# Sample tokens computed beside the prompt blocks instead of in a program of their own

**Profile.** How to read it: one execution, slowest core, us unless ns; L and a number is a source line. 1 busy time by engine, 2 the same in 40 slices (tenths; PEclk the granted TensorE clock), 3 DMA queues, 4 the chain that set the end, 5 groups by cost and what they waited for, 6 DMA issues and landing times. The chain is left out here.

```text
span 3533.8 us, 58177 instructions; the slowest of 8 cores (3509.5 to 3533.8 us)
## 1 busy us (share of the span) xinstructions
PE 2326.0 (66%) x19382; PEld 1828.9 (52%) x19382; DVE 1808.7 (51%) x3450; ACT 1327.2 (38%) x2914; POOL 241.9 (7%) x297
## 2 busy tenths in 40 slices
PE   2555577656786778677777858777785724367554
PEld 1433365545665557466655746665574622255322
DVE  0234755416666655656666566666656202444472
ACT  0234435313653454365345436544543202111131
POOL 1110001110000000000000000000000000112150
PEclk9776698876998989699888979888897966555565
DMA  7994379993634545373454537345453597233595
GB/s 126 198 199 83 57 221 206 191 223 115 211 120 153 187 140 191 123 230 108 153 186 149 185 127 235 98 148 186 161 171 120 196 89 252 73 119 136 194 314 202
DMA packets 281006, 581.19 MB, mean 164 GB/s; under 512 B 48128, under 2 KB 151952, under 8 KB 280688
## 3 DMA queue, kind: packets, MB, share of 16 engines
q1 hardware_dynamic: 151344, 429.60, 38.3%
q0 software_dynamic: 129376, 147.88, 20.8%
HBM read 551.39 MB, written 77.80 MB: 178 GB/s over the span
## 5 line engine op out<-in xcount | busy, mean ns | idle before, releaser
L375 PE MATMUL PS<-hnT_p,wslot 128*128 128x256 bf16 x7424 | 935.2, 287 | 161.4 <-DVE hnT_p L359 63.8
L375 PEld LDWEIGHTS PS<-hnT_p,wslot 128*128 128x128 bf16 x7424 | 746.0, 103 | 309.2 <-issue 185.0
L712 DVE SCALAR_TENSOR_TENSOR tmpA_p<-CIN_p,cw,tmpA_p 128x256 f32<-128x256 f32 x576 | 279.0, 484 | 62.8 <-DVE tmpA_p L712 1.8
L1479 PE MATMUL PS<-wslot,FA_p 128*128 128x256 bf16 x1408 | 170.9, 281 | 74.1 <-DMA wslot<-scr 37.5
L968 PE MATMUL PS<-WA_p,WB_p 128*128 128x128 bf16 (+1 forms) x512 | 119.9, 288 | 107.5 <-ACT WA_p L1073 77.1
L1479 PEld LDWEIGHTS PS<-wslot,FA_p 128*128 128x128 bf16 x1408 | 139.0, 101 | 97.8 <-issue 78.5
L1545 DVE TENSOR_TENSOR FA_p<-tmpA_p,PS 128x256 bf16<-128x256 f32 x176 | 73.3, 420 | 216.6 <-PE PS L375 147.5
L1531 DVE TENSOR_TENSOR XF_p<-XF_p,PS 128x256 f32<-128x256 f32 x128 | 53.6, 418 | 161.4 <-PE PS L1479 153.3
L709 DVE TENSOR_SCALAR tmpA_p<-CIN_p,cw 128x256 f32<-128x256 f32 x192 | 67.8, 353 | 130.1 <-ACT CIN_p L663 128.5
L384 PE MATMUL PS<-wslot,FA_p 128*128 128x256 bf16 x1024 | 125.7, 276 | 10.6 <-DMA wslot<-w_out 7.5
L968 PEld LDWEIGHTS PS<-WA_p,WB_p 128*128 128x128 bf16 x512 | 57.6, 113 | 140.3 <-issue 133.3
(11 more groups left out here) (392 smaller groups left out, 4836.3 us busy)
## 6 DMA issues: line engine op xcount, KB each, us to landing
wslot<-scr SPq DMA_DIRECT2D x692, 512.0 KB, 4.8
scr<-wslot SPq DMA_DIRECT2D x90, 512.0 KB, 7.6
wslot<-w_in POOLq DMA_DIRECT2D x36, 512.0 KB, 22.6
ARENA_s<-cmk POOLq DMA_DIRECT2D x16, 1024.0 KB, 7.1
ARENA_s<-cmv POOLq DMA_DIRECT2D x16, 1024.0 KB, 9.2
wslot<-scr SPq DMA_DIRECT2D x32, 384.0 KB, 5.8
XF_p<-xp POOLq DMA_DIRECT2D x8, 1024.0 KB, 5.2
ORX_p<-xp POOLq DMA_DIRECT2D x8, 1024.0 KB, 6.8
```

Of the source, the lines that this page charges most:

```text
L375: ins = E.e.matmul(pb(b, ntok), lhsT=wv(t, k, ncols, j * 128, 128), rhs=src[:, k * ntok:(k + 1) * ntok], start=(k == 0), stop=(k == nk - 1))
L712: E.e.scalar_tensor_tensor(out=CACC[r][:], in0=CIN[cc % 8][:, i:i + TB], scalar=cw[:, i * 24 + cc:i * 24 + cc + 1], in1=CACC[r][:], op0=AL ...
L1479: ins = E.e.matmul(pb(b, WC)[0:P.tw, :], lhsT=P.FA[:, kk * P.tb + tau * P.tw: kk * P.tb + (tau + 1) * P.tw], rhs=wv(tiles[g][1], k, WC, 0, ...
```

**Starting point.**

| | before |
|---|---|
| median of 3 runs (lowest, highest) | 3556.73 us (3552.86, 3558.01) |
| the profiled execution's own time | 3535.3 us |
| its span | 3533.8 us |
| TensorE busy | 2326.0 us (66%) |
| VectorE busy | 1808.7 us (51%) |
| ScalarE busy | 1327.2 us (38%) |
| moved by DMA | 581.19 MB, mean 164 GB/s |
| mean granted TensorE clock of the slowest core | 0.799 |

**Computes.**

```python
def layer(x, s_ret, s_gdn, conv_buf, mk, mv, ...):       # D_MODEL 1024, D_FF 2816
    h = rmsnorm(x, norm_mix_g)
    rq, rk, rv, rg, qkv, z, bb, aa, ga, gb = split(h @ w_in)
    o_r, s_ret = retention(rotary(rq), rotary(rk), rv, s_ret)      # S = gamma S + k^T v ; o = q S
    y_a = (silu(rg) * groupnorm(o_r)) @ w_branch_a
    q, k, v = split(silu(causal_conv(qkv, conv_buf)))
    o_g, s_gdn = gated_delta(l2norm(q), l2norm(k), v, beta, g, s_gdn)
    # S = e^g (I - beta k k^T) S + beta k v^T ; o = q S
    y_b = (rmsnorm(o_g) * silu(z)) @ w_branch_b
    x = x + (sigmoid(ga) * y_a + sigmoid(gb) * y_b) @ w_out
    x = x + cross_attn(rmsnorm(x), mk, mv)       # 4 heads of 256, 256 memory tokens
    x = x + swiglu(rmsnorm(x))
    return x, s_ret, s_gdn, conv_buf
# prompt: zero states, chunks of 64, memory keys and values from mem_prompt
# sample: given states (retention 4x128x256, delta 8x128x128, fp32) and cached keys and values
#         (256x1024 each, fp32) of every sequence; new states are outputs
```

**Modification.** One program takes the place of two. The sample's 16 tokens use each weight tile while it is there for a prompt block: `w_in` with block 0, `w_a`, `w_b`, `w_out` and `w_xq` with block 1, `w_xo` and the feed-forward with block 7. The sample's recurrences are cut into turns that stand where block 0 had no post stage; three of the six weight buffers hold sample operands meanwhile (the `ph` entries of the plan). The cached attention is spread over the `qkv` tiles of the projections of blocks 3 to 7, with its buffers in tiles of the prompt that are free at that time. The convolution works on channels as partitions, states are updated in place, and the queries of the attention go through DRAM and are broadcast by DMA.

```diff
 def weight_plan():
-    plan = full("w_xk") + full("w_xv") + full("w_xk") + proj + branch
+    plan = full("w_xk") + full("w_xv") + full("w_xk") + proj + [("ph", n, 0, 0, 0) for n in range(3)] + branch
     for _ in range(NBLK - 1):
         plan += proj + post + branch
-    return plan + post + proj + branch + post, len(proj), len(branch), len(post)
+    return plan + post, len(proj), len(branch), len(post)
...
         def slot_free(E, i):
-            if i >= NSLOT:
+            if i >= NSLOT and plan[i - NSLOT][0] == "ph":
+                E.wait_ge("s_u", NS - 1)
+            elif i >= NSLOT:
...
+        SEQS = {blk: list(range(*r)) for blk, r in ((3, (0, 4)), (4, (4, 7)), (5, (7, 10)), (6, (10, 13)), (7, (13, 16)))}
...
+        def pe_smix(E):
+            for s in range(NS + 2):
+                b = s - 1
+                if 0 <= b < NS:
+                    E.wait_ge("s_srb", b); E.wait_ge("s_fm", "qTr")
...
+                    E.wait_ge("s_r", b); E.wait_ge("s_kmg", b)
+                    bu = E.take(("sgu", b), 2, "s_sg", (b, GH - 1))
...
+                yield
+                b = s - 2
...
+                yield
+                b = s
+                if b < NS:
+                    E.wait_ge("s_kmr", b); E.wait_ge("pj", pj_key("rv", 768))
...
+                    E.wait_ge(f"s_gdn_in{b % 2}", b); E.wait_ge("s_l2", "ks")
...
+                yield
+                yield
+                yield
...
+        def io_cache(E, b):
+            if b:
+                E.wait_ge("s_red", (b - 1, 1))
+            E.e.dma_start(out=Kc..., in_=cmk[b]...).then_inc(*K.to("s_kc", b, 16))
+            for n in range(2):
+                E.e.dma_start(out=QB[n], in_=qmid[b:b + 1, n * 512:(n + 1) * 512].partition_broadcast(128))...
+            if b:
+                E.wait_ge("s_vcb", (b - 1, 3))
+            for n in range(4):
+                E.e.dma_start(out=Vc[n], in_=cmv[b]...).then_inc(*K.to("s_vc", (b, n), 16))
...
+        def dve_sscore(E, b):
+            E.wait_ge("s_q", (b, 1)); E.wait_ge("s_kc", b)
...
+        def at_tile(blk, o):
+            j, stage = divmod(o // WC, 3)
+            seqs = SEQS.get(blk, [])
+            return (seqs[j], stage) if j < len(seqs) else (None, None)
...
         def pe_proj(E, blk):
...
+                if blk == 0 and kind == "gb" and o == 0:
+                    pe_sprep(E)
...
+                if blk == 0:
+                    pe_sproj(E, kind, ncols, o, i, t)
+                if kind == "qkv":
+                    b, stage = at_tile(blk, o)
+                    if stage == 2:
+                        pe_soutput(E, b)
...
         def dve_proj(E, blk):
...
+                    if stage == 0:
+                        dve_sscore(E, b)
+                    if stage == 2:
+                        dve_soutput(E, b)
...
-        def pe_prompt(E):
+        rides = lambda blk: (QX if blk == S_NORM else None, QF if blk == LAST else None)     # S_NORM = 1
+        def pe_all(E):
             E.wait_ge("setup_dve", "all")
             pe_mem(E)
             pe_pre(E, 0)
+            pe_norm(E, QI, (SB, "in"))
+            E.wait_ge("norm_T", ((SB, "in"), 0))
             for blk in range(NBLK):
                 pe_proj(E, blk)
-                post = pe_post(E, P, blk - 1) if blk else iter(())
+                post = pe_post(E, P, blk - 1, *rides(blk - 1)) if blk else pe_smix(E)
                 for _ in range(LEAD):
                     next(post, None)
-                mixers(E, blk, pe_ret, pe_setup, pe_chain, pe_rec, pe_gn, pe_rn, post)
-                merge(pe_branches(E, P, blk))
+                mixers(E, blk, pe_ret, pe_setup, pe_chain, pe_rec, pe_gn, pe_rn, post, pe_snorm)
+                merge(pe_branches(E, P, blk, Q if blk == S_NORM else None))
                 if blk < LAST:
                     pe_pre(E, blk + 1)
-            merge(pe_post(E, P, LAST))
+            merge(pe_post(E, P, LAST, *rides(LAST)))
```

More of the change, by code:

```diff
@@ L444, in write_program @@
         tau_before = lambda blk, tau: (blk, tau - 1) if tau else (blk - 1, NT - 1)
         h4 = lambda ap: ap.rearrange("p (h a i) -> p h a i", a=2, i=128)
+        class Sample:
+            tb, nt, tw, t4 = NS, 1, NS, 4 * NS
+        Q = Sample
+        SB = "s"
+        fv = lambda t: t[:, :].bitcast(F32)
+        Q.hnT = sbt("shnT", [128, 8 * NS])
+        Q.RG, Q.Z, Q.GA, Q.GB = [sbt("s" + n, [128, 8 * NS]) for n in ("RG", "Z", "GA", "GB")]
+        SGATE = {"rg": Q.RG, "z": Q.Z, "ga": Q.GA, "gb": Q.GB}
@@ new lines, in write_program @@
+        QI, QX, QF = SampleIn, SampleX, SampleF
+        X = [T.xt(SB)(0) for T in (QI, QX, QF)]
+        PH = [plan.index(("ph", n, 0, 0, 0)) for n in range(3)]
+        QKk, BV, Rr = [fv(wslot[i % NSLOT])[0:NS, :] for i in PH]
+        SGin = [XF[:, 0:1024], XF[:, 1024:2048]]
+        SRin = [fv(FA)[:, 0:1024], fv(FA)[:, 1024:2048]]
+        KR, EGB, kTg = fv(FA)[0:NS, 2048:2560], fv(FA)[:, 2560:2688], fv(FA)[:, 2688:2816]
+        RV, KMr = fv(hnT2)[0:NS, :], fv(P.xn[0])[0:NS, :]
+        SGob, SRob = hnT[:, 0:1024], hnT[:, 1024:2048]
@@ new lines, in pe_sprep @@
+        def pe_sprep(E):
+            E.wait_ge("s_conv_in", 5)
+            for g in range(3):
+                b = E.take(("sh", g), 1, "s_conv", (g, 2, 0))
+                for c in range(8):
+                    ch = g * 8 + c
+                    ins = E.e.transpose(pb(b, 48, c * 48), SCst[ch // 4][:, (ch % 4) * 128:(ch % 4 + 1) * 128], ident_f[0:48, 0:48])
+                ins.then_inc(*K.to("s_tr", ("h", g)))
+            E.wait_ge("pj", pj_key("qkv", 2816))
+            b = E.take("sx", 1, "s_conv", (2, 3, 0))
+            for ch in range(24):
+                ins = E.e.transpose(pb(b, NS, ch * NS), PJq[ch // 4][:, (ch % 4) * 128:(ch % 4 + 1) * 128], ident_f[0:NS, 0:NS])
+            ins.then_inc(*K.to("s_tr", "x"))
+            E.wait_ge("s_rope", ("rq", 1, 3))
+            b = E.take(("st", "qTr"), 1, "s_fm", "qTr")
+            for h in range(RH):
+                ins = E.e.transpose(pb(b, NS, h * NS), QRh[h // 2][:, (h % 2) * 128:(h % 2 + 1) * 128], ident_f[0:NS, 0:NS])
+            ins.then_inc(*K.to("s_tr", "qTr"))
+            E.wait_ge("s_sq", 1)
+            b = E.take("ss", 1, "s_ln", 1)
+            for g in range(2):
+                ins = E.e.matmul(pb(b, 128, g * 128), lhsT=ones_f[:], rhs=SQs[g], start=True, stop=True)
+            ins.then_inc(*K.to("s_tr", "ss"))
+            E.wait_ge("s_dt", ("d", 1))
+            b = E.take("egb", 1, "s_l2", "ks")
+            for n in range(2):
+                E.e.matmul(pb(b, 128, n * 128), lhsT=ones_f[0:NS, :], rhs=EGd[n], start=True, stop=True).then_inc(*K.to("s_egm", n))
+            E.wait_ge("s_l2", "k")
+            b = E.take("skt", 2, "s_fm", "k")
+            for h in range(GH):
+                ins = E.e.transpose(PS[0:NS, b * 512 + h * 128: b * 512 + (h + 1) * 128], kTg[:, h * NS:(h + 1) * NS], ident_f[:, :])
+            ins.then_inc(*K.to("s_tr", "k"))
+            E.wait_ge("s_qkv", 2)
+            b = E.take("svt", 2, "s_dt", 4)
+            for h in range(GH):
+                ins = E.e.transpose(PS[0:NS, b * 512 + h * 128: b * 512 + (h + 1) * 128], QKVf[2][:, h * NS:(h + 1) * NS], ident_f[:, :])
+            ins.then_inc(*K.to("s_tr", "v"))
@@ new lines, in io_sconv, with io_sconv_out @@
+        def io_sconv(E):
+            for c in range(4, 6):
+                E.wait_ge("norm_tr", ((0, "in"), c - 4))
+                E.e.dma_start(out=SCst[c], in_=sconv[:, :, c * 512:(c + 1) * 512].rearrange("b i c -> (b i) c")).then_inc(*K.to("s_conv_in", c, 16))
+        def io_sconv_out(E):
+            E.wait_ge("pj", pj_key("qkv", 2816))
+            for c in range(6):
+                E.e.dma_start(out=scs[:, 2, c * 512:(c + 1) * 512], in_=PJq[c]).then_inc(*K.to("s_scs", "conv_b" if c == 5 else c, 16))
@@ new lines, in sp_sstore @@
+        def sp_sstore(E):
+            for b in range(NS):
+                p = b % 2
+                E.wait_ge("s_sr", (b, RH - 1))
+                E.e.dma_start(out=srs[b].rearrange("h d v -> d h v"), in_=SRin[p].rearrange("d (h v) -> d h v", v=RDV)).then_inc(*K.to(f"s_ret_out{p}", b, 16))
+                E.wait_ge("s_sg", (b, GH - 1))
+                E.e.dma_start(out=sgs[b].rearrange("h d v -> d h v"), in_=SGin[p].rearrange("d (h v) -> d h v", v=GDV)).then_inc(*K.to(f"s_gdn_out{p}", b, 16))
@@ new lines, in act_kmr, with act_smix @@
+        def act_kmr(E, b):
+            if b == 0:
+                E.wait_ge("s_rope", ("rk", 1, 4)); E.wait_ge("s_conv", (2, 2, 0))
+            else:
+                E.wait_ge("s_a", b - 1)
+            E.e.activation(out=KMr, in_=KR, func=AF.Copy, scale=ident_f[0:NS, b:b + 1]).then_inc(*K.to("s_kmr", b))
+        def act_smix(E):
+            for s in range(NS + 2):
+                b = s - 1
+                if 0 <= b < NS:
+                    E.wait_ge("s_b", b)
```

(170 more changed lines are left out.)

1047 lines of the change are left out of this document (463 added, 584 removed).

**Outcome.** New time over old: 0.9111, so faster.

The changed kernel takes 3238.46 us (median of 4 runs, 3235.61 to 3245.82) where the kernel before, run beside it, takes 3557.37: a ratio of 0.9111, 95% interval 0.909 to 0.9131, so 8.9% faster. The forecast was 3160 us, its range 3070 to 3270. Some executions of each of these kernels, the one before too, run at a lower granted clock and take 1.6 to 5% longer; the ratios, and the medians of the experiments, leave these out.

The account below looks back on a forecast made before the run. The prediction held that the sample program's 626 us at the end ran with no engine full; removing them and adding 230 us beside prompt work saves 396 from 3556.73, giving about 3160 us, between 3070 and 3270.

Parts of the forecast that it names:

- projection and preparation: Sample's projection beside block 0, waiting for weights: about 5 us; its preparation, a chain across three engines: about 20 us.
- block 0's branches: Block 0's last branch weights, whose buffers come free late: 10 us added.
- blocks 1 and 2 with the norms: Sample's branches, output and query projections with block 1: 20 us added; norms: 5 us.
- the last post stage: It already waits for weights (TensorE 98.73 of 177 us), so of 32 us more about 25 show.
- The recurrences' term: Block 0's mixers: TensorE's 180 us become about 110, VectorE brings over 80; a third to a half shows, 95 us.
- The attention's term: Blocks 3 to 7: VectorE and TensorE fit the projections' gaps; 2 MB a sequence costs 3 us each, 50 us.
- The way to a slower kernel: Recurrences serialize with block 0's chain, losing 262 us; cache loads starve five blocks by 80 us each: about 3680 us; slower 0.03.

**Why the prediction was right in kind and 78 us short.**

The main cause of the result is the one that was forecast: the sample tokens' program, 626 us at the end in which no engine was full, is gone, and its work beside the prompt blocks costs 338 us by the traces (307 by the medians), not 626. The time went from 3557.37 to 3238.46 us. The forecast had put 230 us on that work; two of its terms were too small, and some 30 of the 338 us lie in the executions that were traced, not in the change.

- **The structure of the sum held.** The stretches for projection and preparation (25 us forecast, 30 measured), block 0's branches (10, 7), blocks 1 and 2 with the norms (25, 17) and the last post stage (25, 26) came within 8 us. The last one came out partly by luck: of 32 us of TensorE work 7 were to vanish in its waits for weights, but TensorE's work there grew by 26.7 us (132.1 to 158.8) and all of it showed, while these waits stayed (30.5 to 29.2 us).
- **The recurrences' term was mis-sized: 95 us forecast, 164 measured.** The step that failed said that TensorE's 180 us at the low clock would be about 110 at the clock of later blocks, and that a third to a half of all work would show (95 us is half of these 110 and VectorE's 80; and by the 0.87 granted in a later block 180 us at 0.56 make 116, not 110). TensorE's work stayed at 171 us: a group of fp32 products took 1.99 us at its first start, right after dense work, and 3.75 us in the midst of the stretch, whose granted clock was 0.63 (later blocks 0.87). And nearly all of it showed, 164 us: block 0's mixers before were a chain in which TensorE was busy 74 of 136 us, but every engine executes its list in order, so when 7 us of the sample's products stand in TensorE's list (as from 440.0 to 447.1 us) the chain's next product waits behind them. Two runs show it. With only 8 of the 16 sequences the kernel took 85 us less, the TensorE time of 8 sequences (8 x 10.7). With all recurrences ahead of the mixers it took only 48 us more, so running side by side hid little but the waits of the recurrences themselves, about 37 us.
- **The attention's term was mis-sized and its reason wrong: 50 us forecast, 89 measured.** The step that failed said that VectorE and TensorE fit into the projections' gaps and that the 2 MB of cache per sequence would cost. With an eighth of the cache loaded the time did not change (ratio to the kernel before 0.9132 against 0.9111, inside the intervals). What the runs showed in its place, for 51 of the 89 us, are the stops of ScalarE, which the forecast had not looked at, and of VectorE, of which either one left in place kept the time up. A projection goes round TensorE, ScalarE (eviction), VectorE (convolution), ScalarE (activation, square) and TensorE again, tile by tile. ScalarE's insertion (conversions of the cached values, and an exponential between two loads of its function table) stops its list for 5.2 us a sequence, VectorE's (products and sums) for 4.7 us. With VectorE's part cut the ratio was 0.9124, with ScalarE's table loads gone 0.909, and with its conversions cut too about 0.910: no change. With both engines' parts cut it was 0.8968, 51 us less. The measured 5.6 us a sequence (89 / 16) are about one such stop and not two. That fits stops that fall into the same wait, and VectorE's does: without it TensorE's waits for this round, summed over the four blocks 3 to 6, went only from 79 to 76 us (38 in the kernel before). ScalarE's does only in part: without its table loads and most of its conversions these waits fell to 66 us, but TensorE's own work grew by 11 us at a slightly lower granted clock. What the rest of the 89 us is made of stays open.
- **The way to a slower kernel did not happen.** It had the recurrences lose their whole 262 us and the cache loads starve five blocks by 80 us each. Measured were 164 us and 18 us a block (89 / 5), and TensorE's waits for DMAs grew by 2 us in four blocks (5 to 7).

Open: whether a kernel with its recurrences at the full clock would get back the difference between 3.75 and 1.99 us a group. No run made TensorE's products cheaper and left the rest of the recurrences as it is.

**What to carry to other kernels.**

Work put between the instructions of a chain can cost nearly its whole time on the engine that both share in order, here 164 of 171 us, with little but its own waits hidden. So take the guest's busy time there, at the clock that its own kind of work was granted, as the first estimate. Where a stage goes round several engines, look at the share of all of them, ScalarE too, and ask of each insertion how long it stops the list at once. If cutting one suspect changes nothing, cut the suspects together before dropping them: two stops of like length can hide each other. And look at the clock as well as at the waits: a shorter wait can be paid back in slower work.

**What was not expected of the hardware.**

- The granted clock stayed low while TensorE worked: in the run with the recurrences alone it was 0.57 over 208 us of which TensorE's records cover 169.92, with fp32 products whose operands have 16 rows or 16 columns. A later block with bf16 products on 128 rows had 0.87 at 239.77 busy of 327.86 us. Type and shape cannot be the whole reason: block 0's mixers alone, bf16, had 0.66 at 80.00 busy of 154 us. The two levels show in one group's duration, 3.75 and 1.99 us.
- A change of ScalarE's table and back around one small exponential took 2.81 us (1449.32 to 1452.13), 1.28 us for each load. The Trainium skill, in "ScalarE: Activation LUTs", section "What ACT_TABLE_LOAD costs", gives about 1.28 us for the load and 1.38 us more of draining for every switch. The first agrees. The second does not show here: the next instruction started 0.01 us after the load, and before the load back the engine stood for 0.02 us.
- An element-wise cost of about 4 us a sequence on an engine 76% busy (55.24 of 73 us) could be removed without any gain, because another engine's stop of 5.2 us stood in the same round.
